# One recurrence level ahead of the attention steps on VectorE, and four small reorderings

## The edit

- VectorE: level 4 of recurrence heads 0 and 1 (ticks 60 and 78) is issued before the attention steps and the gate's product (unit_finish) of its tick, instead of after them. The body of a level becomes a function, otherwise unchanged.
- ScalarE: the scaling of the probabilities (R) of the tick two after a head's "o" step moves to the end of the tick before, ahead of that tick's unit_read.
- Lower bounds: the differences, the exponentials, the rest, and a negated gain, which all stood at tick 27, are spread over ticks 27 to 31, behind the attention steps.
- Feed-forward: the high and low halves of operands 2, 1, 3 and 4 move from products 11, 12, 13 and 15 to 12, 13, 15 and 16; those of 4 stand behind the weights' steps.

```diff
--- before.py
+++ after.py
@@ -167,8 +167,8 @@
     return {0: [("X", 2)],
             1: [("p_root", 3), ("x2", 3, 0)], 2: [("x2", 3, 1)], 3: [("X", 3), ("S", 1, 0), ("S", 3, 0)], 4: [("q_sum", 3)],
             5: [("X", 4), ("S", 2, 0), ("S", 4, 0)], 6: [("q_root", 3), ("h2", 3, 0)], 7: [("X", 5), ("h2", 3, 1)],
-            8: [("S", 1, 1), ("S", 3, 1)], 9: [("X", 6), ("S", 2, 1), ("S", 4, 1)], 10: [("X", 7)], 11: [("T", 0), ("L", 2)],
-            12: [("Y", 0), ("L", 1)], 13: [("L", 3)], 14: [("T3", 0)], 15: [("Z", 0), ("L", 4)]}.get(n, [])
+            8: [("S", 1, 1), ("S", 3, 1)], 9: [("X", 6), ("S", 2, 1), ("S", 4, 1)], 10: [("X", 7)], 11: [("T", 0)],
+            12: [("Y", 0), ("L", 2)], 13: [("L", 1)], 14: [("T3", 0)], 15: [("Z", 0), ("L", 3)]}.get(n, [])
 
 
 def weight_steps(n):
@@ -683,6 +683,9 @@
     def query_early(tick, i):
 
         return ROPE_UNITS[query_unit(i)] < tick // 2 - 2
+
+    def scaled_early(tick):
+        return any(("o", h) in recurrence_steps(tick - 2) for h in range(NREC))
 
     def recurrence_steps(tick):
 
@@ -1405,9 +1408,6 @@
                 for i in range(2 * RG, RT):
                     row_squares(i)
                 row_root(2)
-            if tick == LB0:
-                act.wait_ge(sem("lb_step"), 1)
-                act.activation(lbt[:, 2:4, :], lbt[:, 0:2, :], ACT.Exp).then_inc(sem("lb_step"), 1)
             keys_first = ("kta", NREC - 1) in recurrence_steps(tick)
             if not keys_first:
                 for n in split_at(tick):
@@ -1442,7 +1442,7 @@
                 elif step == "R" and ("prep", 1) in recurrence_steps(tick):
                     unit_probabilities(i)
                     key_rows(1)
-                elif step == "R":
+                elif step == "R" and not scaled_early(tick):
                     unit_probabilities(i)
                 elif step == "S":
 
@@ -1469,6 +1469,9 @@
                         h = slice(HD * g, HD * g + HD)
                         ins = copy(mix[h, t, P * j:P * j + P], BO[h, P * g:P * g + P])
                     ins.then_inc(sem("at_out"), 1)
+            if tick == LB0 + 1:
+                act.wait_ge(sem("lb_step"), 1)
+                act.activation(lbt[:, 2:4, :], lbt[:, 0:2, :], ACT.Exp).then_inc(sem("lb_step"), 1)
             if tick == AT0:
                 act.wait_ge(sem("r_diag"), 3)
                 act.wait_ge(sem("r_bc"), 2)
@@ -1551,6 +1554,8 @@
                 for step, i in attention_steps(tick + 1):
                     if step == "Q" and query_early(tick + 1, i):
                         query_rows(i)
+                    if step == "R" and scaled_early(tick + 1):
+                        unit_probabilities(i)
                 unit_read(tick // 2)
                 if tick // 2 >= UNITS - CH:
                     mix_high(tick // 2 - (UNITS - CH))
@@ -1755,6 +1760,8 @@
             for name, q in weight_steps(n):
                 if name in "XYZW":
                     job_high((name, q))
+            if n == 2 * EARLY:
+                sum_high(4)
             if n == PIX["P7", FT - 1]:
                 down_hi(0)
             if n == PIX["P4", FT - 1]:
@@ -2278,12 +2285,15 @@
         first_low(1, range(KT))
         row_angles(0)
 
-        def lower_bound():
+        def bound_exponents():
 
             dve.wait_ge(sem("const_in"), NCONST)
             then(dve.tensor_tensor(lbt[:, 4, :], lbl[:, 0, :], lbl[:, 1, :], ALU.max))
             dve.tensor_tensor(lbt[:, 0, :], lbl[:, 0, :], lbt[:, 4, :], ALU.subtract)
             dve.tensor_tensor(lbt[:, 1, :], lbl[:, 1, :], lbt[:, 4, :], ALU.subtract).then_inc(sem("lb_step"), 1)
+
+        def lower_bound():
+
             dve.wait_ge(sem("lb_step"), 2)
             then(dve.tensor_tensor(lbt[:, 5, :], lbt[:, 2, :], lbt[:, 3, :], ALU.add))
             then(dve.reciprocal(lbt[:, 6, :], lbt[:, 5, :]))
@@ -2404,6 +2414,25 @@
                 dve.tensor_tensor(act_lo[:, 4 * kk:4 * kk + 4, cols(c)], mix[:, 4 * kk:4 * kk + 4, cols(c)],
                                   act_hi[:, 4 * kk:4 * kk + 4, cols(c)].bitcast(F32), ALU.subtract).then_inc(sem("mix_lo"), 1)
 
+        def level_steps(h, n):
+
+            if n == 0:
+                dve.wait_ge(sem("hk_prep"), 2 * h + 1)
+                key_step(h, n, True)
+            dve.wait_ge(sem("level_mm"), LEVELS * h + n + 1)
+            if n == 0 and h == 0:
+                dve.wait_ge(sem("pool_set"), 4 + CH)
+            decay(h, n)
+            if n < LEVELS - 1:
+                dve.copy_predicated(late_scores(n), bc(lmask[:, n].unsqueeze(2), [P, 2, NBLK // 2, P // 2]),
+                                    BL[n % 2].rearrange("p (e m s) -> p e m s", e=2, s=1 << n)).then_inc(sem("level_read"), 1)
+            dve.wait_ge(sem("key_moved"), LEVELS * h + n + 1)
+            key_step(h, n, False)
+            dve.wait_ge(sem("level_step"), 3 * (LEVELS * h + n) + 3)
+            if n < LEVELS - 1:
+                dve.wait_ge(sem("g_prod"), LEVELS * h + n + 1)
+                key_step(h, n + 1, True)
+
         for tick in range(TICKS):
             if tick == 4:
                 row_diag(1)
@@ -2412,10 +2441,6 @@
             if tick == AT0:
                 dve.wait_ge(sem("const_in"), NCONST)
                 then(dve.tensor_scalar(nsink[:], sink[:], -1.0, None, ALU.mult))
-            if tick == LB0:
-                lower_bound()
-                dve.wait_ge(sem("g_in"), 16)
-                then(dve.tensor_scalar(gain[:, PRE_FFN, :], gain[:, PRE_FFN, :], -1.0, None, ALU.mult))
             if tick == AT0 - 4:
                 first_low(2, range(0, 2))
             for step in rot_steps(tick):
@@ -2424,6 +2449,9 @@
             for step in recurrence_steps(tick):
                 if step[0] == "on":
                     out_norm(step[1])
+            ahead = [step for step in recurrence_steps(tick) if step[0] == "level" and step[1] < NREC - 2 and step[2] == 4]
+            for step in ahead:
+                level_steps(*step[1:])
             for step, i in attention_steps(tick):
                 t, j, e = i // NBLK, i % NBLK, i % 2
                 k0 = WIN if j == 0 else 0
@@ -2457,6 +2485,13 @@
                     dve.wait_ge(sem("at_pv"), i)
                     dve.tensor_tensor(pt_prev[:], pt_all[:], bc(tri[:, 1, :].unsqueeze(1), [P, NKV, P]), ALU.mult)\
                         .then_inc(sem("at_ptp"), 1)
+            if tick == LB0:
+                bound_exponents()
+            if tick == LB0 + 2:
+                lower_bound()
+            if tick == LB0 + 4:
+                dve.wait_ge(sem("g_in"), 16)
+                then(dve.tensor_scalar(gain[:, PRE_FFN, :], gain[:, PRE_FFN, :], -1.0, None, ALU.mult))
             if tick == 17:
                 row_angles(2)
             if tick == AT0 - 2:
@@ -2486,24 +2521,8 @@
                         ins = dve.tensor_tensor(own_scores(a), pair_columns(BL[a]), own_mask(a), ALU.mult)
                     ins.then_inc(sem("diag_read"), 1)
                     dve.wait_ge(sem("diag_read"), h + 1)
-                if step[0] == "level":
-                    n = step[2]
-                    if n == 0:
-                        dve.wait_ge(sem("hk_prep"), 2 * h + 1)
-                        key_step(h, n, True)
-                    dve.wait_ge(sem("level_mm"), LEVELS * h + n + 1)
-                    if n == 0 and h == 0:
-                        dve.wait_ge(sem("pool_set"), 4 + CH)
-                    decay(h, n)
-                    if n < LEVELS - 1:
-                        dve.copy_predicated(late_scores(n), bc(lmask[:, n].unsqueeze(2), [P, 2, NBLK // 2, P // 2]),
-                                            BL[n % 2].rearrange("p (e m s) -> p e m s", e=2, s=1 << n)).then_inc(sem("level_read"), 1)
-                    dve.wait_ge(sem("key_moved"), LEVELS * h + n + 1)
-                    key_step(h, n, False)
-                    dve.wait_ge(sem("level_step"), 3 * (LEVELS * h + n) + 3)
-                    if n < LEVELS - 1:
-                        dve.wait_ge(sem("g_prod"), LEVELS * h + n + 1)
-                        key_step(h, n + 1, True)
+                if step[0] == "level" and not ahead:
+                    level_steps(h, step[2])
                 if step[0] == "u":
                     dve.wait_ge(sem("u_mm"), h + 1)
                     dve.wait_ge(sem("g_prod"), LEVELS * (h + 1))
@@ -2895,6 +2914,8 @@
                     job_low((name, q))
                 else:
                     weight_sums(name, q)
+            if n == 2 * EARLY:
+                sum_low(4)
             down_steps(n)
         for v in range(2, NSTEP):
             down_lo(v)
```

## What the kernel has to compute

```python
h = _rmsnorm(x, g_pre_mix)
aq, ak, av, rq, rf, ri, rg = jnp.split(h @ w_in, SPLIT_POINTS, axis=-1)
...
a = _swa_prompt(q, k, v, sinks)
f = lb + (1.0 - lb) * jax.nn.sigmoid(rf.astype(F32))
...
o, S_new = _hgrn2_scan(qr, log_f, kr, ir, S0)
o = o * lax.rsqrt(jnp.mean(o * o, axis=-1, keepdims=True) + EPS) * rec_norm.astype(F32)
o = o.reshape(B, T, REC_VWIDTH) * jax.nn.silu(rg.astype(F32))
mix = jnp.concatenate([a, o], axis=-1).astype(x.dtype) @ w_out
x = x + _rmsnorm(mix, g_post_mix)
h2 = _rmsnorm(x, g_pre_ffn)
ffn = (jax.nn.silu(h2 @ w_gate) * (h2 @ w_up)) @ w_down
x = x + _rmsnorm(ffn, g_post_ffn)
```

## The kernel as it stood

| what | value |
|---|---|
| median of 3 runs | 1178.89 us (1178.26 to 1178.94) |
| the profiled execution | 1179.54 us, span 1177.8 us, granted clock 0.998 |
| TensorE matmul busy | 1165.0 us, 99% |
| TensorE weight load busy | 1147.4 us, 97% |
| VectorE busy | 874.2 us, 74% |
| ScalarE busy | 533.7 us, 45% |
| GpSimd busy | 242.2 us, 21% |
| weight loads of the levels' products (L1940) idle for VectorE | 3.0 us, 4 times, longest 1.0 |
| weight loads of the scores (L1886) idle for nothing shown | 0.8 us, 2 times, longest 0.5 |

### Profiler output for the unedited kernel

One profiled execution on the slowest core, in us unless ns is written; L12 is line 12 of the kernel. 1 busy time (PEld: TensorE's weight loads), 2 busy tenths in 40 slices (PEclk: granted clock), 3 DMA queues, 4 the chain that ended last, 5 costly groups with the idle time before them and its releaser, 6 DMA issues.

```text
span 1177.8 us, 22993 instructions
## 1 busy us (share of the span) xinstructions
PE 1165.0 (99%) x8962; PEld 1147.4 (97%) x8962; DVE 874.2 (74%) x1493; ACT 533.7 (45%) x1192; POOL 242.2 (21%) x190
## 2 busy tenths in 40 slices
PE   9999999999999999999999999999999999999998
PEld 9999999999999999999999999999999999999997
DVE  4988587776677747799777888888887565567676
ACT  6766656745253744564222322322322235455533
POOL 1000010201120000000232365765674020000011
PEclk9999999999999999999999999999999999999999
DMA  9521101006562243253454648766864286678446
GB/s 298 144 84 34 37 19 39 19 3 125 53 157 81 84 152 94 73 158 93 138 157 153 193 162 251 234 225 224 251 233 162 101 271 189 211 255 272 147 103 118
DMA packets 173548, 170.65 MB, mean 145 GB/s; under 512 B 23064, under 2 KB 125224, under 8 KB 172912
## 3 DMA queue, kind: packets, MB, share of 16 engines
q1 hardware_dynamic: 171264, 166.00, 46.8%
q0 software_dynamic: 2176, 3.18, 1.8%
HBM read 117.59 MB, written 52.58 MB: 144 GB/s over the span
## 4 chain that ended last, share of the span: by engine, by line
PE 86%; DVE 7%; ACT 3%; issue 2%; DMA 1%; SPq 0%; DVEq 0%; ACTq 0%
PE pair L2069 33%; PE pair L2109 17%; PE pair L1811 16%; PE pair L2028 7%; PE pair L1940 2%; PE pair L1886 1%; PE pair L2171 1%; PE pair L1901 1%; PE pair L1905 1%; DMA mix<-x_cols_dram 1%; DVE w_lo L2594 1%; PE pair L1925 1%; DVE mix L2666 1%; DMA raw<-w_in_dram 1%; PE pair L1957 1%
## 5 line engine op out<-in xcount | busy, mean ns | idle before, releaser
L2069 PE MATMUL pair<-act_hi,w_hi 128*128 128x258 f32 x704 | 199.1, 283 | 1.1 <-DVE u_tmp L2744 1.1
L2069 PE MATMUL pair<-act_lo,w_hi 128*128 128x258 f32 x704 | 198.6, 282 | 0.0
L2069 PE MATMUL pair<-act_hi,w_lo 128*128 128x258 f32 x704 | 198.6, 282 | 0.0
L2109 PE MATMUL pair<-a_ring,w_hi 128*128 128x258 f32 x1056 | 191.6, 284 | 0.5 <-DVE mix L2804 0.4
L1811 PE MATMUL pair<-act_hi,w_hi 128*128 128x344 f32 x528 | 177.0, 335 | 0.6 <-DVE act_lo L2242 0.5
L1811 PE MATMUL pair<-act_hi,w_lo 128*128 128x344 f32 x528 | 169.2, 320 | 0.0
L1811 PE MATMUL pair<-act_lo,w_hi 128*128 128x344 f32 x528 | 168.9, 320 | 0.0
L2109 PEld LDWEIGHTS pair<-a_ring,w_hi 128*128 128x128 f32 x1056 | 163.1, 189 | 1.5 <-DVE mix L2804 0.8
L1261 ACT ACTIVATE w_hi<-rawx 128x512 fp32r<-128x512 f32 (+2 forms) x97 | 68.7, 709 | 195.9 <-PE pair L2069 84.6
L2069 PE MATMUL pair<-s_hi,w_hi 128*128 128x258 f32 x528 | 149.2, 283 | 0.5 <-DVE w_lo L2594 0.5
L2069 PE MATMUL pair<-mix_r,w_hi 128*128 128x258 f32 x528 | 149.3, 283 | 0.0
(11 more groups left out here) (382 smaller groups left out, 2629.1 us busy)
## 6 DMA issues: line engine op xcount, KB each, us to landing
raw<-w_up_dram SPq DMA_DIRECT2D x26, 512.0 KB, 5.2
a_in<-h_sums SPq DMA_DIRECT2D x44, 258.0 KB, 3.3
rawx<-w_gate_dram SPq DMA_DIRECT2D x22, 512.0 KB, 5.1
w_quarter<-w_down_dram SPq DMA_DIRECT2D x44, 256.0 KB, 3.7
w_sums<-w_quarter SPq DMA_DIRECT2D x44, 256.0 KB, 4.7
rawx<-w_sums SPq DMA_DIRECT2D x44, 256.0 KB, 4.0
raw<-w_in_dram SPq DMA_DIRECT2D x18, 512.0 KB, 4.1
h_scratch<-mix SPq DMA_DIRECT2D x23, 258.0 KB, 2.1
```

What stands on the lines that cost most here:

```text
L2069: mm = pe.matmul(pair[psum_pair(n)][:, s, 0:QW], a[:, r, half + k, :], b, start=(k == 0 and i == 0), stop=(k == 3 and i == 2))
L2109: mm = pe.matmul(dpair(mt)[:, s, 0:a.shape[1]], b[:, cut], a, start=(m == 0 and n == 0), stop=(m == HALVES - 1 and n == 2))
```

## Measured

The kernel needs nearly the same time, 0.31% more.

The changed kernel takes 1183.56 us (median of 9 runs, 1180.51 to 1184.89) against 1178.94 us of the kernel before beside it (9 runs, 1177.86 to 1180.9). The ratio is 1.0031, with a 95% interval of 1.0023 to 1.0039: 0.31% slower, about 3.7 us. The two medians as they stand lie 4.6 us apart, the upper end of that interval; this document goes by the ratio. The median lies 1 us above the upper end of the forecast range; by the ratio, on the 1178.89 us from which the forecast started, it would be 1182.5 us, just inside it. The profiled execution of the changed kernel took 1184.89 us.

What follows compares the result with a forecast made beforehand. TensorE, busy 99% of the span, was taken to bound the kernel, so only its waits could be won. Terms -0.9 - 1.2 - 0.4 + 2.0 + 1.7 - 0.4 + 0.8 = +1.6 us gave 1180.5 us, 8 in 10 between 1177.4 and 1182.6.

Steps and rivals of the forecast that it cites:

- the price of the last low halves: At the feed-forward products: the last low halves, 2.37 us, end about a microsecond after their product could start; +0.8 us.
- The early level makes TensorE wait for the previous block's masked product: Level 4, two heads: the product follows the level, done at about 178.0 while TensorE wants it at 175.93.
- It is the lateness of that one product: Attention's second value product: the early level's cost is TensorE's wait for the previous block's product, about 2 and 1.7 us.
- way to a slower end: Delayed attention steps and gate's products make following levels late; both heads pay 2 us without return: 1182.2 us.
- The early level costs 2.0 us in the first head, 1.7 in the second: Level 4 of two heads: TensorE waits for the previous block's product, +2.0 and +1.7 us by estimate.
- 0.4 come back at a later level: At a later level: a wait of some 0.4 us may go in return, -0.4 us.
- VectorE's read of a bank gains 1.2 us: First feed-forward products: the 1.3 us wait shrinks as the pair of low halves now follows the bank read; -1.2 us.
- The probabilities scaled earlier gain 0.9 us: Turn of the probabilities: ScalarE's scaling runs before the gate's activations, so the 1.0 us wait shrinks; -0.9 us.
- the lower bounds taken off the path of one attention step 0.4: One attention step: the lower bounds leave its path, gaining at most 0.4 us.
- The sum, +1.6 us: Whole kernel: -0.9 - 1.2 - 0.4 + 2.0 + 1.7 - 0.4 + 0.8 = +1.6 us, no change beyond 0.2%, slow side.

## Review

### Why the prediction was right on the mechanism and short on the size

The forecast was 1180.5 us, no change beyond 0.2% and on the slow side; 1183.56 us was measured, 0.31% slower. The main cause is the early level: with only level 4 of two heads put back in its old place, the loss fell from 0.31 to 0.07%. The step of the prediction that was off most is the price of the last low halves, 0.8 us, where 2.2 were measured.

- *The early level makes TensorE wait for the previous block's masked product.* Right, and it is the main cause. The early level makes VectorE stand idle for 1.29 us, waiting for ScalarE's copy of the keys, with the attention steps queued behind; the product came 3.3 us later than before and TensorE waited 2.03 us in each of the two heads. With the level put back alone the kernel took 1180.49 us (1.0007 of before, against 1.0031); with the early level as the only change, 1182.39 us. The Trainium skill (PSUM — Partial Sum Buffer, section Engine vs sequencer instructions) says that VectorE's queue is strictly first in, first out; the trace agrees, for the product, whose input ScalarE had written by 169.93 (169.55 + 0.38), began only at 177.27, after the level.
- *It is the lateness of that one product.* Too narrow. With that product moved ahead of the level, the kernel still took 1181.71 us, and TensorE waited for scores and levels instead, 0.77 us in one place. With only the half of the level ahead that needs nothing of ScalarE, VectorE's idle time fell to 0.22 us, one wait of 0.3 us at the scores was left, and the kernel took 1181.16 us. What costs is for the most part the foreign wait put at the head of the queue: 1.29 of the 2.03 us; the other 0.7 are the level's own work, by estimate. The prediction's way to a slower end, both heads paying in full and the following levels late (1182.2 us), was half right: both heads paid, but the waits at the levels did not grow (2.7 us after, 3.0 before).
- *The early level costs 2.0 us in the first head, 1.7 in the second, and 0.4 come back at a later level.* 2.1, 2.1 and 0.4 by the traces. ScalarE's copy came just as late in both heads.
- *With the low halves moved behind it, VectorE's read of a bank gains 1.2 us, and the low halves, now late, give back 0.8.* The gain was 1.3, the loss 2.2: this is the term that was mis-sized most. The last low halves were taken to end near 553 us, a microsecond after their product could start, that is, at about 552. In the changed kernel they ended at 558.05 and the product could start at 556.0; less the 4.4 us by which that kernel was late before these products, this is 553.6 and 551.6. The end came later than taken because VectorE reached that place 1.5 us earlier, where 1.2 to 2.3 had been forecast, and then waited 0.27 us for these operands' high halves, which ScalarE also makes later. The start came earlier because the product, which started at 552.76 in the kernel before, moved up by the whole 1.3 us that were saved. With the halves put back alone the kernel took 1181.92 us: this part lost about 1.1 us instead of gaining 0.4.
- *The probabilities scaled earlier gain 0.9 us, the lower bounds taken off the path of one attention step 0.4.* They gave 1.0 and 0.6, but the first lost 0.6 again one product further, where TensorE came to the next scores too early.
- *The sum, +1.6 us.* With the measured terms -0.6 + 2.1 - 1.0 + 0.6 + 2.1 - 0.4 - 1.3 + 2.2 = +3.7 us, about the measured 0.31%; the agreement is in part luck. The sum comes from one execution of each kernel, and it leaves out 0.5 us that a wait for a weights' low half gave back and 0.3 us lost at the start. The two profiled executions differ by more, since the later one had 3.4 us more at half clock, which cost 1.5 us; among runs of equal mean clock the difference of the kernels remains. The slow end of the range was too low because the slowest way that was thought of, 1182.2 us, took the waits of both heads in full but not the 2.2 us for the low halves.

Not run: the change without both losing parts. By the ratios it would come out at 1.0031 - 0.0024 - 0.0009 = 0.9998 of the kernel before, that is, unchanged, if the parts add.

### What to carry to other kernels

Before a step is moved ahead in an engine's queue, look for waits in its middle, not only at its start: if another engine answers them later than the old place came, the difference becomes idle time for everything queued behind. Here a step of four instructions could go ahead up to its second at a cost of 0.3 us at most that the trace shows; cut it there. And price a delayed operand against the consumer's new start: a wait that is saved upstream makes every later deadline earlier by the same amount, so the next tight one must be read too.

### What was not expected of the hardware

TensorE's granted clock fell to half while its busy share stood at 100%, during or right after the decode rows' products of one moving column: for 3.4 us in the trace before, 6.8 us after. It did not fall at that place in the runs with the level put back and with the low and high halves put back. With the level put back it fell later, for 3.4 us, right after TensorE had waited 2.2 us at the feed-forward products (granted clock 0.59 from 553 to 557 us). The traces' records know two levels there, full (2.4 GHz) and half (1.2 GHz). The Trainium skill (TensorE: Matmul & The Clock Gate, section What's actually happening) names these two states of the clock gate, and the traces agree: all means between, like 0.53 and 0.62, are mixtures. A second stretch of 3.4 us cost 1.5 us of time. The two runs without any at the decode rows won little by it: TensorE then waited 1.4 and 1.9 us for ScalarE's key rows. Why the clock fell in some executions and not in others no run shows.
